# FFN1 of an encoder layer on 8 cores: the first column group as eight ordinary products, operand sums on another engine

### What does this kernel compute?

```python
def rmsnorm(x, g):
    y = x * lax.rsqrt(jnp.mean(x * x, axis=-1, keepdims=True) + EPS)
    return y * g

def swiglu(x, wg, wu, wd):
    return (jax.nn.silu(x @ wg) * (x @ wu)) @ wd

h = concat(meta_tokens, x)                                                    # (1040, 1024)
h = h + 0.5 * swiglu(rmsnorm(h, g_ffn1), w1_gate, w1_up, w1_down)             # the change acts here
h = h + mixers(rmsnorm(h, g_mix)) @ w_o                                       # two attention groups
h = h + 0.5 * swiglu(rmsnorm(h, g_ffn2), w2_gate, w2_up, w2_down)
return rmsnorm(h, g_final)[:, N_META:]
```

### What was edited?

The first group is computed as eight ordinary products per side, sixteen steps in place of fourteen. A step is now (i, k, j): column half i of the weights, half k of the contraction, token half j. The two values of k accumulate in one pair of PSUM banks, and ScalarE copies the result out; the first group has no weight sums and no result additions on VectorE. The tokens' first half takes the first eight steps. The second group is interleaved by side (`PRODUCTS`, two sides in turn), VectorE makes the 16 pieces of `x_sum` in steps 7 to 10 of its own order (`x_sums` is new, GpSimd's `operand` is deleted), and GpSimd makes the second group's weight sums after that point. The raw up weights of the second group go to a place of their own (`w_raw_late`), which is also the second place of the raw down weights. The order of loads follows from this. The core of the diff:

```diff
 PRODUCTS = (1, 2, 6, 7, 5, 3, 4)
-HEAD = (1, 2, 5, 6, 3, 7, 4)
+OPERANDS = (1, 2, 8, 3, 5, 6, 7, 4)
 W_PLAIN = {1: (0, 0), 2: (0, 1), 4: (1, 1)}
...
           7: ((0, 0), (1, 0), ALU.subtract)}
-SUM_ORDER = (5, 6, 7, 3)
-X_PLAIN = {1: (0, 0), 2: (1, 0), 3: (1, 1)}
+X_PLAIN = {1: (0, 0), 2: (1, 0), 8: (0, 1), 3: (1, 1)}
 X_SUMS = (5, 6, 7, 4)
...
           5: (((1, 1), (1, 0)), ((0, 1), (0, 1))), 3: (((0, 1), (0, 1)),), 4: (((1, 0), (1, 0)),)}
-HEAD_ADDS = {2: C_ADDS[2], 5: (((0, 1), (1, 0)), ((1, 1), (1, 0))), 3: C_ADDS[3], 4: C_ADDS[4],
-             6: (((1, 0), (1, 0)), ((0, 1), (0, 1)), ((1, 1), (1, 1))), 7: (((1, 0), (1, 0)), ((1, 1), (1, 1)))}
-
-
-STEPS = [(0, _x, _m) for _m in HEAD for _x in range(2)]
-for _g in range(1, GROUPS - 1):
+
+STEPS = [(0, _x, (_i, _k, _j)) for _j in range(2) for _x in range(2) for _k in range(2) for _i in range(2)]
+PLAIN = len(STEPS)
+STEPS += [(1, _x, _m) for _x in range(2) for _m in PRODUCTS[:2]]
+STEPS += [(1, _x, _m) for _m in PRODUCTS[2:] for _x in range(2)]
+for _g in range(2, GROUPS - 1):
     STEPS += [(_g, _x, _m) for _x in range(2) for _m in PRODUCTS]
...
     g, x, m = STEPS[s]
-    return (C_ADDS if g else HEAD_ADDS).get(m, ())
+    return C_ADDS.get(m, ()) if g else ()
+
+
+def copied(s):
+
+    g, x, m = STEPS[s]
+    if g:
+        return (1, 0) if m == 1 else None
+    i, k, j = m
+    return (i, j) if k else None
+
+
+def pair_use(s):
+
+    return 2 * (s // 4) + s % 2 if s < PLAIN else s - PLAIN // 2
+
+
+def pair_before(s):
+
+    if s < PLAIN and STEPS[s][2][1] or pair_use(s) < 3:
+        return None
+    return max(r for r in range(s) if pair_use(r) == pair_use(s) - 3)
 
...
         wd_raw = [sb(f"wd_raw{k}", [P, 2, D], at=h_at + 8 * D * k) for k in range(2)]
+        w_raw_late = sb("w_raw_late", [P, 2, DC, P], at=h_at + 8 * D)
+        LATE_RAW = 3
         wd_sum = sb("wd_sum", [P, 4, D // 2], at=h_at + 16 * D)
...
             k = LOADS.index((g, x))
-            if k in (1, len(LOADS) - 1):
-                return w_sum[(3 if k == 1 else 6) + PLACE_OF[m]]
+            if k in (3, len(LOADS) - 1):
+                return w_sum[(3 if k == 3 else 6) + PLACE_OF[m]]
             return w_sum[PLACE_OF[m]]
 
+        def raw_of(k):
+            return w_raw_late if k == LATE_RAW else w_raw[k % 2]
+
         def w_part(g, x, part):
...
             i, k = part
-            return w_raw[LOADS.index((g, x)) % 2][:, i, k * KH:(k + 1) * KH, :]
+            return raw_of(LOADS.index((g, x)))[:, i, k * KH:(k + 1) * KH, :]
 
...
             g, x, m = STEPS[s]
+            if g == 0:
+                return w_part(g, x, m[:2])
             return w_part(g, x, W_PLAIN[m]) if m in W_PLAIN else sum_place(g, x, m)[:]
+
+        def operand_of(s):
+
+            g, x, m = STEPS[s]
+            return m if g else {kj: n for n, kj in X_PLAIN.items()}[m[1:]]
 
...
                     sp.wait_ge(s_n, 2 * DC)
+                if j == 1:
+                    sp.wait_ge(s_w_hi, LAST_OF[LOADS[LATE_RAW]] + 1)
                 if j >= 2:
...
-                sp.wait_ge(s_w_hi if k >= 4 else s_w_lo, LAST_OF[LOADS[k - 2]] + 1)
+                if k == LATE_RAW:
+                    sp.wait_ge(s_n, DC + KH)
+                elif k == LATE_RAW + 2:
+                    sp.wait_ge(s_raw[k % 2], 32)
+                    sp.wait_ge(s_w_lo, LAST_OF[LOADS[k - 4]] + 1)
+                else:
+                    sp.wait_ge(s_w_hi if k >= 4 else s_w_lo, LAST_OF[LOADS[k - 2]] + 1)
                 load(k)
 
+            next_load(LATE_RAW)
             next_load(2)
-            next_load(3)
-            for s in range(14, LAST):
-                j, x = divmod(s - 14, WD_EVERY)
-                if x == 0 and j < GROUPS:
+            next_load(LATE_RAW + 2)
+            for s in range(PLAIN, LAST):
+                j, x = divmod(s - PLAIN, WD_EVERY)
+                if x == 0 and j < GROUPS and j != 1:
                     wd_load(j)
-                i, x = divmod(s - 25, WD_EVERY)
+                if s == LAST_OF[1, 1] - 2:
+                    wd_load(1)
+                i, x = divmod(s - PLAIN - 11, WD_EVERY)
                 if x == 0 and 0 <= i < GROUPS:
                     wd_store(i)
-                k, x = divmod(s + 10, len(PRODUCTS))
-                if x == 0 and 4 <= k < len(LOADS):
+                k, x = divmod(s + 8, len(PRODUCTS))
+                if x == 0 and 6 <= k < len(LOADS):
                     next_load(k)
-                g, x = divmod(s - 21, 2 * len(PRODUCTS))
+                if s == LAST_OF[1, 0] - 2:
+                    next_load(4)
+                g, x = divmod(s - PLAIN - 7, 2 * len(PRODUCTS))
                 if x == 0 and 0 <= g < GROUPS:
...
                 pe.wait_ge(s_w_lo, s + 1)
-                if s >= 3:
-                    pe.wait_ge(s_copy, counts["copies"][s - 3])
-                    if counts["adds"][s - 3]:
-                        pe.wait_ge(s_add, counts["adds"][s - 3])
+                before = pair_before(s)
+                if before is not None:
+                    pe.wait_ge(s_copy, counts["copies"][before])
+                    if counts["adds"][before]:
+                        pe.wait_ge(s_add, counts["adds"][before])
+                n = operand_of(s)
+                first, stop = (g or not m[1], g or m[1])
                 banks = product_banks(s)
                 for c in range(KH):
-                    if g == 0 and x == 0:
-                        pe.wait_ge(s_x_lo, KH * HEAD.index(m) + c + 1)
+                    if (s, c) == (3, 2):
+                        norm1_spread(1)
+                    if g == 0 or (g, x) == (1, 0):
+                        pe.wait_ge(s_x_lo, KH * OPERANDS.index(n) + c + 1)
                     for q in range(2):
...
                         last = mm3(banks[:, q, :], w_hi[s % SLOTS][:, c, :], w_lo[s % SLOTS][:, c, :],
-                                   x_hi[m][:, c, cols], x_lo[m][:, c, cols], c == 0, c == KH - 1)
+                                   x_hi[n][:, c, cols], x_lo[n][:, c, cols], bool(first) and c == 0, bool(stop) and c == KH - 1)
                 last.then_inc(s_mm, 1)
...
                     act.wait_ge(s_n, 2 * DC)
-                if m == 1:
+                if copied(s):
                     act.wait_ge(s_mm, s + 1)
-                    act.activation(c_block(g, x, (1, 0)), product_banks(s), ACT.Copy).then_inc(s_copy, 1)
+                    act.activation(c_block(g, x, copied(s)), product_banks(s), ACT.Copy).then_inc(s_copy, 1)
 
             def gate_silu(g):
-                act.wait_ge(s_add, counts["adds"][LAST_OF[g, 0]])
+                if g == 0:
+                    act.wait_ge(s_copy, counts["copies"][LAST_OF[g, 0]])
+                else:
+                    act.wait_ge(s_add, counts["adds"][LAST_OF[g, 0]])
                 gate = c_f32[c_place(g, 0)]
...
-            for c in range(4):
+            for c in range(2):
                 norm1_square(1, c)
...
                     x_high(m, c)
-                    if m == 1 and c % 2:
+                    if c % 2 and (m, c) != (2, KH - 1):
                         for i in range(2):
-                            norm1_square(1, 3 + c + i)
-
-            operand_at = {2: 5, 3: 6, 6: 3, 8: 7, 10: 4}
+                            norm1_square(1, KH * (m - 1) + c + 1 + i)
+
+            operand_at = {3: 8, 5: 3, PLAIN - 4: 5, PLAIN - 2: 6, PLAIN: 7, STEP_OF[1, 1, 3] - 2: 4}
             for s in range(len(STEPS)):
...
                 c_copies(s)
-                if s == 1:
+                if s == 2:
                     norm1_std(1)
+                if s == 7:
                     load_table(ACT.Silu)
...
                 for g in range(GROUPS):
-                    if s == (LAST_OF[g, 1] if g in (0, GROUPS - 1) else LAST_OF[g, 0] + 1):
+                    if s == (LAST_OF[g, 1] if g in (1, GROUPS - 1) else LAST_OF[g, 0] + 1):
                         gate_silu(g)
...
-                dve.wait_ge(s_x_hi, KH * HEAD.index(m) + c + 1)
-                if m == 3:
-                    dve.wait_ge(s_x_sum, KH * X_SUMS.index(7) + c + 1)
+                dve.wait_ge(s_x_hi, KH * OPERANDS.index(m) + c + 1)
                 dve.tensor_tensor(x_lo[m][:, c, :], x_f32(m, c), f(x_hi[m][:, c, :]), ALU.subtract).then_inc(s_x_lo, 1)
+
+            def x_sums(m):
+
+                for c in range(KH):
+                    if m == 5:
+                        one, two = b[0, 1], b[0, 0]
+                    elif m == 6:
+                        dve.wait_ge(s_x_sum, KH * X_SUMS.index(5) + c + 1)
+                        one, two = b[1, 1], x_sum[5]
+                    elif m == 7:
+                        one, two = b[1, 1], b[0, 1]
+                    else:
+                        dve.wait_ge(s_x_sum, KH * X_SUMS.index(6) + c + 1)
+                        one, two = b[1, 0], x_sum[6]
+                    if c == 0:
+                        dve.wait_ge(s_x_lo, KH * OPERANDS.index(3) + KH)
+                        dve.wait_ge(s_n, 2 * DC)
```

(149 more changed lines are left out.)

### What did one profiled run look like?

One profiled execution on the slowest core, in us unless ns is written; L12 is line 12 of the kernel. 1 busy time (PEld: TensorE's weight loads), 2 busy tenths in 40 slices (PEclk: granted clock), 3 DMA queues, 4 the chain that ended last, 5 costly groups with the idle time before them and its releaser, 6 DMA issues.

```text
span 951.0 us, 15958 instructions; the slowest of 8 cores (936.4 to 951.0 us)
## 1 busy us (share of the span) xinstructions
PE 902.1 (95%) x6599; PEld 855.8 (90%) x6599; DVE 601.3 (63%) x759; ACT 445.8 (47%) x659; POOL 290.9 (31%) x191
## 2 busy tenths in 40 slices
PE   1859999999999999999999799999999999999997
PEld 1759999999999999999999799999999987578886
DVE  4998665755566565665676655564584837379862
ACT  5534544444454435434454333334523545577662
POOL 1792564433556354331300000000403410015431
PEclk9988999999999999999999799999999999988887
DMA  8003444584454644314599556566525455679960
GB/s 256 21 1 131 149 155 169 177 256 146 156 212 155 184 187 165 125 45 162 166 266 281 172 166 192 185 183 176 185 86 188 143 179 198 221 242 332 334 242 22
DMA packets 45559, 166.63 MB, mean 175 GB/s; under 512 B 6408, under 2 KB 7984, under 8 KB 33712
## 3 DMA queue, kind: packets, MB, share of 16 engines
q1 hardware_dynamic: 45456, 165.60, 53.0%
q0 software_dynamic: 32, 0.01, 0.0%
HBM read 133.03 MB, written 32.57 MB: 174 GB/s over the span
## 4 chain that ended last, share of the span: by engine, by line
PE 88%; POOL 2%; DMA 2%; DVE 2%; ACT 1%; issue 1%; POOLq 0%; DVEq 0%; ACTq 0%
PE ps L797 27%; PE ps L798 27%; PE ps L799 27%; DMA d_in<-wd_dram 2%; POOL x_sum L2064 2%; PE ps L1107 2%; PE ps L1122 1%; PE ps L913 1%; PE ps L905 1%; POOL w_sum L2083 1%; PE ps L899 0%; PE ps L1053 0%; PE ps L1101 0%; ACT d_hi L1285 0%; DVE d_lo L1683 0%
## 5 line engine op out<-in xcount | busy, mean ns | idle before, releaser
L797 PE MATMUL ps<-x_hi,w_hi 128*128 128x260 f32 x1232 | 354.4, 288 | 16.6 <-DVE x_lo L1639 9.2
L798 PE MATMUL ps<-x_lo,w_hi 128*128 128x260 f32 x1232 | 351.4, 285 | 0.0
L799 PE MATMUL ps<-x_hi,w_lo 128*128 128x260 f32 x1232 | 350.1, 284 | 0.0
L797 PEld LDWEIGHTS ps<-x_hi,w_hi 128*128 128x128 f32 x1232 | 234.8, 191 | 20.1 <-DVE w_lo L1644 7.8
L799 PEld LDWEIGHTS ps<-x_hi,w_lo 128*128 128x128 f32 x1232 | 235.8, 191 | 0.0
L798 PEld LDWEIGHTS ps<-x_lo,w_hi 128*128 128x128 f32 x1232 | 235.1, 191 | 0.0
L797 PE MATMUL ps<-a_hi,d_hi 128*128 128x260 f32 x616 | 175.8, 285 | 7.2 <-DVE h L1706 7.1
L799 PE MATMUL ps<-a_hi,d_lo 128*128 128x260 f32 x616 | 175.6, 285 | 0.0
L798 PE MATMUL ps<-a_lo,d_hi 128*128 128x260 f32 x616 | 175.5, 285 | 0.0
L1653 DVE TENSOR_TENSOR c<-c,ps 128x520 f32<-128x520 f32 x160 | 108.6, 693 | 93.2 <-PE ps L799 93.2
L1644 DVE TENSOR_TENSOR w_lo<-ps,w_hi 128x512 fp32r<-128x512 f32 x140 | 96.2, 687 | 64.9 <-ACT w_hi L1262 64.9
(11 more groups left out here) (238 smaller groups left out, 1338.8 us busy)
## 6 DMA issues: line engine op xcount, KB each, us to landing
raw<-in_w_slabs_dram SPq DMA_DIRECT2D x33, 1024.0 KB, 9.8
a_in<-act_dram SPq DMA_DIRECT2D x34, 520.0 KB, 5.8
act_dram<-c SPq DMA_DIRECT2D x11, 1040.0 KB, 8.3
wd_raw<-in_w_down_dram SPq DMA_DIRECT2D x11, 1024.0 KB, 9.9
wd_dram<-wd_sum SPq DMA_DIRECT2D x11, 1024.0 KB, 11.8
w_raw<-in_w_gate_dram SPq DMA_DIRECT2D x10, 1024.0 KB, 6.3
w_raw<-in_w_up_dram SPq DMA_DIRECT2D x10, 1024.0 KB, 7.1
d_in<-wd_dram SPq DMA_DIRECT2D x20, 512.0 KB, 4.5
```

What stands on the lines that cost most here:

```text
L797: pe.matmul(o, wh, xh, start=first, stop=False)
L798: pe.matmul(o, wh, xl, start=False, stop=False)
L799: return pe.matmul(o, wl, xh, start=False, stop=last)
```

### How long did it take before?

| | before |
|---|---|
| median of 3 runs | 946.5 us (945.68 to 949.61) |
| profiled execution, its time / span of its slowest core (core 0) | 952.88 us / 951.0 us |
| spans of the 8 cores | 936.4 to 951.0 us |
| PE, DVE, ACT, POOL busy | 902.1, 601.3, 445.8, 290.9 us |
| DMA | 166.63 MB, mean 175 GB/s |

### Did it help?

The edit hardly moved the run time (+0.44%).

| | before | after |
|---|---|---|
| median | 946.6 us (944.5 to 949.6, 9 runs) | 951.2 us (949.0 to 952.5) |
| ratio to before, 95% interval | | 1.0044 (1.0031 to 1.0058) |
| profiled span, slowest core | 951.0 us, core 0 | 949.4 us, core 7 |
| matmuls started, 40 to 160 us, mean of 8 cores | 843 | 847 |

The kernel is slower by 0.44%, 4.2 us. Medians, ranges and ratios leave out executions in which a die ran at a lower granted clock (here one of the nine, at 981.6 us), and the single profiled executions stand the other way round because in that of before the slowest core had a granted clock of 0.81 from 880 us on. The ratio is what counts.

The account below looks back on a forecast made before the run. TensorE was taken to bound FFN1. Its lost 19.7 us less 5.8 us for two added steps gives about 14 us; with 5 us of losses, 946.5 - 14 + 5 = 937.5 us, range 931.5 to 943.5.

Parts of the forecast that it names:

- What TensorE lost before, 19.7 us: First group, 40 to 80 us: TensorE starts 169 matmuls where 333 fit; the missing 164 are 19.7 us, the gain available.
- The 1 us allowed for the squares' sum of the second token half, at step 3: First group: the squares' sum of the second token half may hold step 3 for 1 us.
- Two steps more, 5.8 us: First group: the change adds two steps of TensorE work, 5.8 us, taken off the 19.7 us gain.
- VectorE beside GpSimd, 3 to 5 us around steps 9 to 12: Steps 9 to 12: four blocks of operand sums on VectorE, slowed while GpSimd makes weight sums, lose 3 to 5 us.
- priced a piece at 0.96 us: VectorE's operand sums: a piece needs 0.63 us alone and 0.96 us in the mean with GpSimd at work.
- step 32 may wait about 1 us for weights whose load now starts later: At step 32, TensorE may wait about 1 us because the load of its weights starts later.
- later stages keep their order: From 80 us on TensorE is full and later stages keep their order, so the gain of about 14 us is on the path.

### Why was the prediction wrong?

**What it said.** 937.5 us (931.5 to 943.5), faster, with a chance of 0.05 for slower. Measured: 4.2 us slower, ratio 1.0044.

**The main cause.** The change does fill TensorE from 40 to 60 us with the first group's eight plain products per side. Three new waits behind them take all of it back: matmuls started from 40 to 160 us, in the mean of the cores, are 843 before and 847 after, and the change adds 48 to the work, 5.8 us at 0.120 us each. That is 5.3 us more by count, against 4.2 us measured (2.9 to 5.5). The largest of the three waits is not at the plain products but two groups later: the store of the first group's sums of down weights stands in the DMA queue behind two loads that wait for their places. It is issued at 121.5 us though its data is ready at 101.9 us. GpSimd stands 32.6 us for it, the third group's weight sums come late, and TensorE loses 8.2 us between 120 and 160 us on the slowest core, 6.7 us in the mean. With the second group's down sums moved behind those weight sums the kernel took 942.0 us, ratio 0.9963 to the kernel before; with the store alone issued earlier 941.3 us, ratio 0.9954. Either one-place edit makes the changed kernel faster than before.

**What TensorE lost before, 19.7 us.** Right in size and place: 164 of 333 matmuls were missing between 40 and 80 us on core 0, 18.5 us in the mean of the cores, and with the change 40 to 60 us starts 163 of 167. The 1 us allowed for the squares' sum of the second token half, at step 3, was not needed: no core waits more than 0.2 us there.

**Two steps more, 5.8 us.** Right: 6,647 matmuls against 6,599, and a full step takes 2.88 us.

**VectorE beside GpSimd, 3 to 5 us around steps 9 to 12.** Right in size, partly by luck. The prediction spread the loss over four blocks of operand sums. Only the first block met GpSimd on core 7: its four pieces took 5.80 us, three of them 4.08, while each later block took 2.5 us with GpSimd idle. That one block cost a wait at step 10 and 4.7 us. The prediction priced a piece at 0.96 us, a mean over 16 pieces of which only some lay beside GpSimd's work; in this block it took 1.45 us, and the trace before has a block of four low parts at 5.30 us beside GpSimd (core 0, 67.72 us). With GpSimd held back until the operand sums were done, that wait was gone, but most of its price came back at the next meeting of the two engines: ratio 1.0018, 2.5 us less than the change.

**What was left out: the second meeting.** The prediction counted no VectorE time behind step 12. At step 20 VectorE has four low parts of an operand (4.70 us beside GpSimd) and a product of up and gate (2.29 us) between two weight splits (the low parts of the weight blocks that TensorE needs next); it was 5.4 us of TensorE's time. With the low parts made one step earlier the blocks took 2.52 and 1.23 us, the wait fell from 3.9 to 0.3 us and the ratio to 0.9996.

**The step that failed: "step 32 may wait about 1 us for weights whose load now starts later", with its premise that later stages keep their order.** Step 32 is the third group's first product with a weight sum. The step was named rightly and its cause wrongly. The load was in time: its data landed at 124.6 us, and with GpSimd free to use it at once, TensorE waited for nothing. What was late was a store in the same queue, issued only after two loads that had to wait for their places. In the kernel before, the same store was issued 4.2 us after its data was ready, GpSimd stood 13.4 us and TensorE lost nothing; with the change it was issued 19.6 us after, GpSimd stood 32.6 us and TensorE lost 8.2 us. The reason is in the order of the queue: the interleaved second group keeps its gate weights in use to its last step but one, and the load that waits for their place, issued at 118.7 us, stands ahead of the store. The prediction followed each engine's data and not SyncE's order of issue. Mis-sized by 7 us (5.7 in the mean of the cores), with the 5.4 us of the second meeting, it makes up most of the 13.7 us between 937.5 and 951.2.

**Was the idea wrong?** No. With the down sums moved, GpSimd held back and the low parts one step earlier, all three together and with the same arithmetic, the kernel took 935.7 us against 947.5 us for the kernel before, ratio 0.9868 (0.9848 to 0.9889). That is near the forecast of 937.5 us, but for a schedule that the change didn't have.

**The clock's part.** A wait costs more than its length. After the 3.2 us wait at 60.8 us on core 7 of the changed kernel, matmuls start 0.22 us apart for 3.8 us, half the rate of 0.12: the lower of TensorE's two levels (1.2 and 2.4 GHz):

```profile
60.49 0.28 PE L847 MATMUL ps<-x_hi,w_lo 128*128 128x260 f32 x1
63.97 0.39 PE L845 MATMUL ps<-x_hi,w_hi 128*128 128x260 f32 x1 [3.19 <-DVE w_lo L1717]
64.19 0.32 PE L846 MATMUL ps<-x_lo,w_hi 128*128 128x260 f32 x1
64.31 0.42 PE L847 MATMUL ps<-x_hi,w_lo 128*128 128x260 f32 x1
64.53 0.42 PE L845 MATMUL ps<-x_hi,w_hi 128*128 128x260 f32 x1
...
68.11 0.28 PE L845 MATMUL ps<-x_hi,w_hi 128*128 128x260 f32 x1
68.23 0.28 PE L846 MATMUL ps<-x_lo,w_hi 128*128 128x260 f32 x1
```

So 3.2 us of wait became 4.7 us lost, 3.9 became 5.4, and 5.5 became 8.2. On core 4 the same 3.2 us cost 48 matmuls, 5.8 us. The Trainium skill, page "TensorE: Matmul & The Clock Gate", section "What's actually happening", says that the throttled clock is the default and activity lifts it. The rows agree: the first matmuls behind the wait start at half the rate, later ones at the full rate.

**The two engines' contention.** The Trainium skill, page "SBUF — State Buffer", section "Who interferes with whom", says that a VectorE instruction with two SBUF inputs contends with a GpSimd instruction that reads SBUF, and one with at most one SBUF input doesn't. This case's trace agrees: in the run in which GpSimd was held back until the operand sums were done, an `x_lo` piece, both inputs in SBUF, took 1.72 us beside GpSimd's late weight sums (6.88 for four) and 0.63 alone, while a weight split that reads PSUM took 0.68 us at 99.47 us, with GpSimd at work, as it does alone.

**What stays open.** By the ratios the edits are worth more than the matmuls show: all three together bring 16.7 us (from 1.0044 to 0.9868) where 109 matmuls are 13.1 us. The profiled executions, 951.2 and 937.3 us, differ by 13.9 us, near the count. The intervals of the two ratios take up about 3 us of the difference; the rest was not followed up. The edit to the low parts at step 20 both parts two blocks of VectorE work and takes them out of GpSimd's way, and no run tells which of the two closed the wait.

### What carries over to other kernels?

When a change reorders steps, write out the order of every in-order queue around it, the DMA issuer's too, and ask of each wait in it what stands behind it: here a store whose data was ready waited 20 us behind loads that weren't due, and a full engine three links away paid for it. The Trainium skill, page "PSUM — Partial Sum Buffer", section "Engine vs sequencer instructions", says that the queues of ScalarE, VectorE and GpSimd are strictly first in, first out; this case's trace agrees: the third group's gate weights had landed at 124.6 us, and GpSimd, standing for the store, began their sums at 135.7 us. Cost the work between two deadlines of an engine at its contended length, at every place where the two engines meet, and not only in the first steps.

### What did the runs show that was not expected?

A wait of 5.5 us cost TensorE 8.2 us, the rest at half the clock. Issuing the store earlier made GpSimd's sums 4.3 us earlier, and that was enough: the wait was 0.6 us, the granted clock stayed at 1.00, and in the mean of the cores 5.7 of 6.7 us came back.

Holding GpSimd back did not remove contention but moved it: four pieces that took 2.5 us alone took 6.88 us in the new place, 2.7 times as long. Which engine pays was not fixed either. On core 0 of the changed kernel it was GpSimd:

```profile
56.12 14.46 POOL L2139 TENSOR_TENSOR w_sum<-w_raw_late 128x512 f32<-128x512 f32 x1 [26.21 <-DVE x_lo L1694]
56.55 2.53 DVE L1712 TENSOR_TENSOR x_sum<-b,b 128x520 f32<-128x520 f32 x4
```

One weight sum, 1.3 us alone, took 14.46 us while all 16 operand sums went by at their uncontended length. Step 10 did not wait on that core; the gap came at 80.0 us, with 2.25 us, where it lies with GpSimd held back.
